# Layer C of a hybrid encoder step: the decay product in three 64x64 blocks per head, and decay differences and turned y moved to ScalarE

### What is the reference?

```python
def ssd_scan(x, Bm, Cm, dt, A, S0):            # chunks of C = min(CHUNK, L) rows
    ...
    def body(S, inp):
        xc, bc, cc, dtc = inp
        acum = jnp.cumsum(dtc * A, axis=1)
        seg = acum[:, :, None] - acum[:, None, :]
        lm = jnp.exp(jnp.where(causal, seg, -jnp.inf))
        cb = jnp.einsum('btgn,bsgn->btsg', cc, bc)
        y = jnp.einsum('btsg,btsgh,bsgh,bsghp->btghp', cb, lm, dtc, xc)
        y = y + jnp.einsum('btgn,bghpn->btghp', cc, S) * jnp.exp(acum)[..., None]
        al = acum[:, -1]
        S = jnp.exp(al)[..., None, None] * S + jnp.einsum('bsgn,bsgh,bsghp->bghpn', bc, jnp.exp(al[:, None] - acum) * dtc, xc)
        return S, y

def c_mixer(...):                              # 4 groups of 8 heads of 64, state of 128
    ...
    y = y + d_skip.astype(F32).reshape(G_C, HPG_C)[..., None] * xs
    y = y.reshape(B, L, G_C, D_INNER_C // G_C) * jax.nn.silu(z.astype(F32)).reshape(B, L, G_C, D_INNER_C // G_C)
    y = rms_norm(y, g_y.reshape(G_C, D_INNER_C // G_C)).reshape(B, L, D_INNER_C)
    return x + y.astype(x.dtype) @ w_out, S.reshape(B, H_C, P_C, N_C), new_conv
```

### What does the change do?

The decay product of a prompt tile is split at row 64: three 64x64 blocks per head (first half to first half, first half to second half, second half to second half), two of them in one PSUM bank and the third in a second bank, which is that of B and C; the block that the causal mask zeroes is left out. VectorE therefore adds two pieces. The decay differences move from VectorE to ScalarE, as a Relu with a negated sign that the following exponential undoes. The copy of the turned y moves from VectorE to ScalarE, without the norm's weight, which is multiplied into the output weights in the last stage instead.

```diff
@@ layer_c
-            psum[0:2], psum[2], psum[3], psum[4], psum[5], psum[6], psum[7], psum[4], psum[3])
+            psum[0:2], psum[2], psum[3], psum[4], psum[5], psum[6], (psum[7], psum[5]), psum[4], psum[3])
@@ ScalarE
+            def decays(x, before):
+
+                R = x.R
+                done(act, s["intra_full"], before)
+                for h in range(HPG):
+                    ins = A(ed[0:R, h, 0:R], acb[0:R, h, 0:R], ACT.Relu, scale=-1.0, bias=dtk[0:R, HPG + h:HPG + h + 1])
+                ins.then_inc(s["ed_made"], 1)
+                done(act, s["ed_made"], x)
+                A(ed[0:R, :, 0:R], ed[0:R, :, 0:R], ACT.Exp, scale=-1.0).then_inc(s["e_made"], 1)
+
+            def turned(x, before):
+                done(act, s["ytr_full"], x)
+                done(act, s["y_out"], before, 16)
+                A(yT[:, :, 0:x.R], B_YT[:, :].rearrange("p (k r) -> p k r", k=4)[:, :, 0:x.R], ACT.Copy).then_inc(s["yT_made"], 1)
@@ ScalarE, step
-                done(act, s["ed_made"], cur)
-                A(ed[0:R, :, 0:R], ed[0:R, :, 0:R], ACT.Exp).then_inc(s["e_made"], 1)
+                decays(cur, prv)
                 if prv is not None:
                     norm(prv)
                 if cur.half is not None:
                     tanh(cur.half)
                 if nxt is not None:
                     gate(nxt, prv)
-                if nxt is not None and nxt.half is not None and not cur.sample:
-                    channels(nxt.half)
+                h = nxt.half if nxt is not None and not cur.sample else None
+                if h is not None:
+                    channels(h, 0)
+                if prv is not None:
+                    turned(prv, earlier(prv))
+                if h is not None:
+                    channels(h, 1)
@@ VectorE
-            def decays(x):
-
-                R = x.R
-                done(dve, s["ac_in"], x, 32)
-                for h in range(HPG):
-                    ins = V.tensor_scalar(ed[0:R, h, 0:R], acb[0:R, h, 0:R], dtk[0:R, HPG + h:HPG + h + 1], 0.0,
-                                          ALU.subtract, ALU.min)
-                ins.then_inc(s["ed_made"], 1)
...
-                V.tensor_tensor(yb[0:R, :], yb[0:R, :], B_INTRA[0:R, :], ALU.add).then_inc(s["intra_used"], 1)
...
+                    cy(V.tensor_tensor(yb[:, :], yb[:, :], B_INTRA[0][:, :], ALU.add))
+                    V.tensor_tensor(yb[PC:P, :], yb[PC:P, :], B_INTRA[1][PC:P, :], ALU.add).then_inc(s["intra_used"], 1)
...
-            def turned(x, before):
-                R, g = x.R, x.g
-                done(dve, s["ytr_full"], x)
-                done(dve, s["y_out"], before, 16)
-                V.tensor_tensor(yT[:, :, 0:R], B_YT[:, :].rearrange("p (k r) -> p k r", k=4)[:, :, 0:R],
-                                bc(c["vec"][:, V_GY + 4 * g:V_GY + 4 * g + 4], R), ALU.mult).then_inc(s["yT_made"], 1)
@@ TensorE, step
-                done(pe, s["cbm_made"], prv)
+                done(pe, s["intra_used"], prv)
                 T(B_CB[0:R, 0:P], y[:, 0, off:off + R], c["ident"][:, :])
...
                 for n in range(HPG):
-                    ins = M(B_INTRA[0:R, n * PC:(n + 1) * PC], ed[0:R, n, 0:R], xdt[0:R, n * PC:(n + 1) * PC], start=True, stop=True)
+                    own = slice(n * PC, (n + 1) * PC)
+                    if cur.sample:
+                        ins = M(B_INTRA[0][0:R, own], ed[0:R, n, 0:R], xdt[0:R, own], start=True, stop=True)
+                        continue
+
+                    M(B_INTRA[0][0:PC, own], ed[0:PC, n, 0:PC], xdt[0:PC, own], start=True, stop=True)
+                    M(B_INTRA[0][PC:P, own], ed[0:PC, n, PC:P], xdt[0:PC, own], start=True, stop=True)
+                    ins = M(B_INTRA[1][PC:P, own], ed[PC:P, n, PC:P], xdt[PC:P, own], start=True, stop=True)
                 ins.then_inc(s["intra_full"], 1)
@@ project_c
-                        nc.scalar.activation(high[n][:, k, :], raw[n][:, k, :], ACT.Copy).then_inc(s["w_high"], 1)
+                        nc.scalar.activation(high[n][:, k, :], raw[n][:, k, :], ACT.Copy, scale=c["vec"][:, V_GY + k:V_GY + k + 1]).then_inc(s["w_high"], 1)
...
-                        V.tensor_tensor(low_half[n][:, k, :], raw[n][:, k, :], high[n][:, k, :].bitcast(F32), ALU.subtract).then_inc(s["w_low"], 1)
+                        V.scalar_tensor_tensor(low_half[n][:, k, :], raw[n][:, k, :], c["vec"][:, V_GY + k:V_GY + k + 1],
+                                               high[n][:, k, :].bitcast(F32), ALU.mult, ALU.subtract).then_inc(s["w_low"], 1)
```

More of the change, by code:

```diff
@@ L1812, in load_ac @@
             def load_ac(x, before):
-                done(sp, s["ed_made"], before)
-                done(sp, s["eac_made"], before)
+                done(sp, s["e_made"], before)
                 done(sp, s["xdt_made"], before)
@@ L1920, in gate, with channels @@
                 A(zs[x.buf][0:x.R, :], B_Z[0:x.R, :], ACT.Tanh, scale=0.5).then_inc(s["z_tanh"], 1)
-            def channels(h):
+            def decays(x, before):
[10 more added lines that the diff above has]
+                A(yT[:, :, 0:x.R], B_YT[:, :].rearrange("p (k r) -> p k r", k=4)[:, :, 0:x.R], ACT.Copy).then_inc(s["yT_made"], 1)
+            def channels(h, part):
                 v = h.v
-                act.wait_ge(s["tail_set"], v + 1)
+                if part == 0:
+                    act.wait_ge(s["tail_set"], v + 1)
                 if h.first:
-                    for n, i in enumerate(h.slots):
+                    for n in ((0, 1), (2,))[part]:
+                        i = h.slots[n]
                         act.wait_ge(s["uj_full"], 3 * v + n + 1)
@@ L1929, in channels @@
                         A(ub[:, i, UP:UW], B_U[n % 2][:, DEC:DEC + 2 * P], ACT.Copy).then_inc(s["uj_made"], 1)
-                else:
+                elif part == 0:
                     act.wait_ge(s["uj_full"], 3 * v + 2)
                     A(ub[:, h.lo:h.lo + 2, UP:UW], B_U[0][:, :].rearrange("p (j r) -> p j r", j=2), ACT.Copy).then_inc(s["uj_made"], 2)
+                else:
                     act.wait_ge(s["uj_full"], 3 * v + 3)
@@ L1980, in start @@
                 h = Half(0, 0, 0, True, 0)
-                channels(h)
+                channels(h, 0)
+                channels(h, 1)
                 first_tap(h, None)
@@ L1984, in start @@
                 gate(first, None)
-                channels(first.half)
+                channels(first.half, 0)
+                channels(first.half, 1)
             def step(cur, nxt, prv):
@@ L2021, in end @@
                 norm(last)
+                turned(last, earlier(last))
             steps(act, start, step, end)
@@ L2077, in heads_sum @@
                 done(dve, s["intra_full"], x)
-                V.tensor_tensor(yb[0:R, :], yb[0:R, :], B_INTRA[0:R, :], ALU.add).then_inc(s["intra_used"], 1)
+                if x.sample:
+                    cy(V.tensor_tensor(yb[0:R, 0:256], yb[0:R, 0:256], B_INTRA[0][0:R, 0:256], ALU.add))
+                    V.tensor_tensor(yb[0:R, 256:GW], yb[0:R, 256:GW], B_INTRA[0][0:R, 256:GW], ALU.add).then_inc(s["intra_used"], 1)
+                else:
+                    cy(V.tensor_tensor(yb[:, :], yb[:, :], B_INTRA[0][:, :], ALU.add))
+                    V.tensor_tensor(yb[PC:P, :], yb[PC:P, :], B_INTRA[1][PC:P, :], ALU.add).then_inc(s["intra_used"], 1)
                 done(dve, s["intra_used"], x)
@@ L2111, in scan @@
                 cw.tile(x.u)
+                done(dve, s["ac_in"], x, 32)
                 done(dve, s["xtr_full"], x)
@@ L2124, in scan @@
                                 ALU.mult).then_inc(s["m_made"], 1)
-                if alone(x):
-                    turned(before, earlier(before))
                 V.tensor_tensor(heads(xd[0:R, :]), heads(B_XT[0:R, :]), bc(c["dskip"][0:R, g * HPG:(g + 1) * HPG], PC), ALU.mult).then_inc(s["xd_made"], 1)
@@ L2164, in step @@
                     heads_sum(prv)
-                decays(cur)
                 if prv is not None:
@@ L2174, in step @@
                     activated(h)
-                if prv is not None and not alone(cur):
-                    turned(prv, earlier(prv))
                 scan(cur, prv, nxt)
@@ L2194, in end @@
                 norm(last)
-                turned(last, earlier(last))
             steps(dve, start, step, end)
@@ L2301, in step @@
                     channels(h, cur, 1)
+                if alone(cur):
+                    done(pe, s["m_made"], cur)
+                    turned(prv)
+                pe.wait_ge(s["xdt_made"], 1)
                 done(pe, s["m_made"], cur)
-                if alone(cur):
-                    turned(prv)
                 done(pe, s["intra_used"], prv)
                 for n in range(HPG):
-                    ins = M(B_INTRA[0:R, n * PC:(n + 1) * PC], ed[0:R, n, 0:R], xdt[0:R, n * PC:(n + 1) * PC], start=True, stop=True)
+                    own = slice(n * PC, (n + 1) * PC)
[5 more added lines that the diff above has]
```

(1 more changed line is left out.)

### What did one profiled run look like?

One profiled execution on the slowest core, in us unless ns is written; L12 is line 12 of the kernel. 1 busy time (PEld: TensorE's weight loads), 2 busy tenths in 40 slices (PEclk: granted clock), 3 DMA queues, 4 the chain that ended last, 5 costly groups with the idle time before them and its releaser, 6 DMA issues. The chain is left out here.

```text
span 2880.4 us, 43439 instructions
## 1 busy us (share of the span) xinstructions
PE 2697.3 (94%) x15644; PEld 2214.6 (77%) x15644; DVE 1713.2 (59%) x3924; ACT 1285.4 (45%) x2651; POOL 45.4 (2%) x165
## 2 busy tenths in 40 slices
PE   6999999699999985999989999899999999699999
PEld 3788887377777764788868888788877888378887
DVE  3344344555666554688887788787887878621111
ACT  4455555445554543455544455444554444411000
POOL 0000000100000000000000000000000000000000
PEclk9999999899999997999989999999999999699999
DMA  4221221423333334523344334333334332322221
GB/s 175 108 92 69 89 91 64 146 99 112 130 123 122 114 129 145 142 86 88 104 126 117 96 99 136 109 104 102 89 104 137 92 103 74 123 83 108 96 87 60
DMA packets 272054, 307.84 MB, mean 107 GB/s; under 512 B 49943, under 2 KB 206106, under 8 KB 269754
## 3 DMA queue, kind: packets, MB, share of 16 engines
q1 hardware_dynamic: 269938, 300.73, 32.8%
q10 hardware_dynamic: 1992, 5.48, 0.5%
HBM read 221.85 MB, written 84.30 MB: 106 GB/s over the span
## 5 line engine op out<-in xcount | busy, mean ns | idle before, releaser
L2235 PE MATMUL bank<-h_high,region 128*128 128x256 f32 (+1 forms) x3072 | 592.4, 293 | 8.0 <-DMA h_low<-h1T_low_d 8.0
L2235 PEld LDWEIGHTS bank<-h_high,region 128*128 128x128 f32 x3072 | 490.0, 191 | 45.5 <-issue 30.8
L2235 PE MATMUL bank<-h_low,region 128*128 128x256 f32 (+1 forms) x1536 | 437.6, 285 | 0.0
L2235 PEld LDWEIGHTS bank<-h_low,region 128*128 128x128 f32 x1536 | 292.7, 191 | 0.0
L2060 DVE SCALAR_TENSOR_TENSOR conv_acc<-u,convw,conv_acc 128x256 f32<-128x256 f32 (+1 forms) x576 | 247.1, 484 | 25.5 <-ACT conv_acc L1942 23.1
L2226 PE MATMUL bank<-wz_high,h_high 128*128 128x512 f32 (+1 forms) x544 | 224.7, 413 | 4.8 <-DVE region L2151 4.6
L2452 PE MATMUL bank<-region,yT_high 128*128 128x512 f32 (+1 forms) x544 | 212.6, 391 | 4.2 <-DVE yT_low L2418 4.2
L2226 PE MATMUL bank<-region,h_high 128*128 128x512 f32 (+1 forms) x544 | 216.4, 398 | 0.0
L2226 PE MATMUL bank<-wz_high,h_low 128*128 128x512 f32 (+1 forms) x544 | 216.2, 397 | 0.0
L2426 DVE TENSOR_TENSOR x_in<-x_in,bank 128x512 f32<-128x512 f32 (+1 forms) x34 | 23.3, 686 | 272.9 <-PE bank L2452 272.9
L1497 PE MATMUL bank<-region,h0T_high 128*128 128x512 f32 (+1 forms) x544 | 175.5, 404 | 4.0 <-DMA h0T_low<-h0T_low_d 4.0
(11 more groups left out here) (308 smaller groups left out, 5766.7 us busy)
## 6 DMA issues: line engine op xcount, KB each, us to landing
h_high<-h1T_high_d SPq DMA_DIRECT2D x64, 512.0 KB, 6.0
h_low<-h1T_low_d SPq DMA_DIRECT2D x64, 512.0 KB, 6.6
acb<-acT SPq DMA_DIRECT2D x64, 512.0 KB, 3.9
yT<-yT_t SPq DMA_DIRECT2D x64, 256.0 KB, 3.6
yT_in<-yT SPq DMA_DIRECT2D x16, 1024.0 KB, 5.4
xin<-in_x_prompt SPq DMA_DIRECT2D x16, 512.0 KB, 3.6
h0T_high_d<-hT_high SPq DMA_DIRECT2D x16, 512.0 KB, 2.6
h0T_low_d<-hT_low SPq DMA_DIRECT2D x16, 512.0 KB, 3.5
```

The source lines that it names most:

```text
L2235: ins = M(out, wt[:, k, col:col + P], y[h.par][:, k, h.h0:h.h0 + h.n], start=(k == 0 and p == 0), stop=(k == KT - 1 and p == 2))
```

### How fast was the old version?

| | |
|---|---|
| time, median of 3 runs | 2879.8 us (2875.79 to 2881.73) |
| the profiled execution's own time | 2882.82 us |
| its span | 2880.4 us |
| mean granted TensorE clock | 0.965 |
| TensorE matmuls busy | 2697.3 us (94%) |
| TensorE weight loads busy | 2214.6 us (77%) |
| VectorE busy | 1713.2 us (59%) |
| ScalarE busy | 1285.4 us (45%) |

### Did it help?

Slower: a run takes 1.1% more time than it did.

The changed kernel takes 2910.9 us (median of 4 runs, 2908.31 to 2912.89) against 2880.8 us for the kernel before beside it: 1.0106 times as long, 95% interval 1.0091 to 1.0121. It is slower by 30 us. The profiled execution took 2910.68 us with a span of 2908.8 us and a mean granted TensorE clock of 0.965, that of before.

What follows compares the result with a forecast made beforehand. The prediction took TensorE's matmuls to bound each layer C step. It added 13 us for the decay product and 12 for the later convolution, 25 us, less some credit for better overlap: 2895 us, range 2850 to 2940.

Steps and rivals of the forecast that it cites:

- TensorE never pauses, so a step lasts as long as its matmuls.: Steady part of layer C: TensorE's matmuls set the step, so work taken off VectorE shortens nothing by itself.
- The product, estimated at 2.1 us for 48 records and 13 us of loss.: TensorE's decay product: 48 records take 2.1 us instead of about 1.9, +0.2 us in 64 prompt steps, +13 us.
- read as 45 to 50 ns: Spacing of tiny 32x32 records on TensorE, beside the estimate of 35 to 55 ns for each of the 48 records.
- its other side: Decay product: three blocks run side by side, 25 ns a record, 0.7 us saved a step, 2836 us; chance of faster 0.35.
- The chain behind the norm, estimated at some 25 us at most and counted as 12.: Convolution ends about 2.5 us later against 1.7 us of slack; some 0.8 us lost in each of 32 odd steps.
- halving: The odd steps' loss, +25 us at most, was taken as perhaps half and entered the sum as 12 us.
- At group boundaries relief and longer chain cancel.: At group boundaries VectorE's relief and the longer chain behind the norm roughly cancel; no term in the sum.
- a credit of some 10 us for better overlap: Taken off the summed loss of 25 us for better overlap, given only as "some credit", to reach 2895 us.

### Why the prediction had the direction and missed the size

**The cause of the measured outcome.** The change made TensorE's decay product 0.64 us faster in each step (1.73 to 1.09 us), and the kernel 30 us slower, because two chains outside TensorE set the pace of layer C. The main cause is the move of the decay differences to ScalarE, where they put 2.44 us between the norm's square and its logarithm. VectorE, which needs the root before it goes on with the convolution, then idled 2.70 us a step; the activated channels came late for every odd step, and the normed y came late at the group boundaries (TensorE's waits for it there rose from 11.8 to 26.9 us). With the differences alone put back on VectorE the kernel took 2877.6 us instead of 2910.9, odd steps 18.85 us instead of 19.53, and the boundaries 12 us less. That is 33 us less, 29 of them in the steps of layer C: it accounts for the whole loss of 30.

**Where the product's gain went.** Even with that undone the kernel was only 0.13% faster than before (interval 0.03% to 0.23%), though the product alone should give some 35 us (0.64 us, less the 0.09 us by which its first record starts later behind the turned x, times 64 steps). A second chain held it: turned x, VectorE's scan, the gate's last operation `zs`, TensorE's next gate. The faster product let TensorE reach the gate earlier and wait there 0.41 us longer, 26 us over 64 steps. Even steps took 18.85 us with the whole product put back and 18.87 with the three blocks: as long as the gate's last operation stood at its old place, the blocks gained nothing. The 0.14 us by which both lie below the 19.01 of before go with a scan that starts 0.71 us behind the first transpose of x, where it started 0.86 behind it when VectorE still copied the turned y ahead of it; no run puts that copy back alone. With the gate's last operation moved ahead in the scan as well, a step took 18.3 us and the kernel 2849.7 us. Moved ahead alone, with the differences still on ScalarE, it left 2905.2: odd steps rose to 19.90 us as even ones fell to 18.31, and the steps of layer C together gained nothing. Each chain hid the other.

**"TensorE never pauses, so a step lasts as long as its matmuls."** This step failed. The matmul rows show almost no idle time in the steady part, but the rows of the weight loads do: 40.2 us of waiting for `zs` before the change, 56 times. Some 0.6 us of such a wait is covered by the matmul before it (with the whole product put back, 33.0 us of these waits cost nothing: the stretch from the state product to the channels took 6.49 us, against 6.50 with none). Before the change the wait was 0.72 us each time and that stretch took 6.65, so TensorE already lost 0.16 us a step there. VectorE's scan was a little longer than TensorE's work beside it, so what TensorE saved could not be kept.

**The product, estimated at 2.1 us for 48 records and 13 us of loss.** Wrong by its sign: the product took 1.09 us and saved some 35 us of TensorE's time. The step that failed took the pace of small matmuls that follow each other in one place of the array (read as 45 to 50 ns) for blocks that lie in three different places. The reading was off as well: 0.4 us for 8 records is a busy time, with the last record's own 93 ns in each four, and their starts lie 29 ns apart. The closer row is the decay product of the 32-row sample, in the trace before: 16 records of 32x32 weights in one place, which also move 64 columns; their starts lie mostly 56 ns apart.

```profile
1502.60 0.91 PEld L2307 LDWEIGHTS bank<-xdt,ed 32*32 32x32 f32 x16 [1.75 <-DVE ed L2123]
```

In the changed kernel the three blocks of a head started 6 to 7 ns apart, and the starts of the 16 groups of three spread over 0.93 us, mostly 58 ns a group or 20 ns a record: each place keeps that pace, and three run at once. The prediction named this as its other side, at 25 ns a record and 0.7 us a step, and was right on that size; what it made of it, 2836 us, needed both chains to stay short. The Trainium skill, "TensorE: Matmul & The Clock Gate", section "Part 3: Packing small matmuls — row/col tiling", says that matmuls in separate tiles of the array run at the same time, with starts some 4 ns apart. The trace agrees that they do, with starts 6 to 7 ns apart. The first record of the product now comes 0.09 us later behind the turned x than before (4.57 us instead of 4.48). The Trainium skill, "TensorEngine Tiling (Array Packing)", section "Key Properties", says that a change of tiling mode drains the engine. The trace fits that, but no run here isolates it.

**The chain behind the norm, estimated at some 25 us at most and counted as 12.** The mechanism was right: differences between square and logarithm, one more add, a convolution that ends later (2.5 us were forecast, and the chain from the add to the channels grew from 9.43 to 11.90 us), and in the steady part a loss in odd steps only. The estimate of 2.3 us for eight differences was close to 2.44 us; an odd step's wait came out at 0.62 us, where 0.8 was reckoned with. In the 24 odd steps of the steady part that is 15 us, so the 12 came close; no reason was given for halving, and what it left out is the boundaries. The Trainium skill, "ScalarE: Activation LUTs", section "What ACT_TABLE_LOAD costs", gives about 280 ns plus 0.833 ns for each element where the bias is a pointer, and an overlap of about 93 ns from one to the next, which makes 387 ns for 128 elements and 2.44 us for eight, as an estimate. The trace agrees, with a mean of 387 ns and 2.44 us for eight.

**"At group boundaries relief and longer chain cancel."** This step failed too, and for the size it counts as much as the product: put at nothing, the boundaries cost 15 us, and 12 of these came back with the differences on VectorE. TensorE's waits for the normed y, all of them there, were 11.8 us before, 26.9 in the changed kernel and 14.2 with the differences back. The steps there were already held by the norm and the convolution, as waits of up to 4.9 us before the change show, so they have no slack for a longer chain.

**The sum.** 2895 us was forecast and 2910.9 measured, within the range, but the rise was 30 us where 15 were forecast. Its terms were 13 us for the product, 12 for the odd steps and nothing for the boundaries, less a credit of some 10 us for better overlap that no row gave and no run shows. The runs show 15 for the odd steps, 15 at the boundaries, and of the product neither a loss nor a gain that was kept. The direction was right for a reason that held, the longer chain through the norm; that the total came as near as it did, with a loss forecast for a product that became faster, was luck. Both chains together were worth 61 us (2910.9 less 2849.7), of which the forecast priced 12.

One reading is not fully priced. With the whole product put back and the differences left on ScalarE the kernel took 2899.7 us, 11 us faster than the changed kernel, of which 6 lie in the steps of layer C. VectorE's second add is gone there, which takes 0.73 us off the chain from the add to the channels (11.17 us instead of 11.90), and an odd step lasts 0.32 us less (19.21 instead of 19.53). TensorE's product is longer, and the add to the state waits for it again (0.28 us in one step). What each does to the time was not measured apart. Nor was the gate's last operation moved ahead in the kernel before, so how much of the 32 us by which the kernel with both edits beats it (2881.3 beside it) would come without the blocks stays open.

### What carries over to other kernels?

Before work is taken off the engine that seems to bound a loop, find the chains through the other engines that close the same loop, and their slack; what that engine saves beyond the smallest slack returns as a wait. Look at the waits of the weight loads too, since the matmul before them hides the first part (some 0.6 us here). Take the pace of records from the distance of their starts, and not from busy time over count. An operation that is moved to an engine with idle time must not land inside a chain of short dependent steps: 2.44 us on ScalarE between the square and the logarithm cost more than the 1.65 us that VectorE gave up.

### What did the runs show of the hardware?

Three 64x64 products in three quarters of the array, two of them with the same rows and two with the same columns, ran side by side: 48 float32 records, each with its own weight load, in 1.09 us up to the next product, against 1.73 us for 16 records of 128 weight columns. Groups of three followed each other mostly every 58 ns; records of 32x32 weights in one place of the array, with the same 64 moving columns, came mostly every 56 ns. The weight loads of the two blocks with the same rows also started 6 to 7 ns apart and lasted 136 ns each, so they overlapped.
